# VectorE's share of a step's first dense third, moved ahead of the row maxima in three of four attention mixers

## The chip, the core and the metric

The kernel runs on one core of one Trainium2 chip. The metric is the device time of one execution in microseconds (us): 2855.78 before, the median of three runs (2853.09 to 2857.87). The engines go by their trace names: PE is TensorE (matmuls and transposes), DVE is VectorE, ACT is ScalarE, POOL is GpSimd, and SP issues the weight loads.

## What is computed

Two layers over 640 tokens (512 latent, 128 context) of width 1024. Each layer runs four attention mixers on one normalised input, then a mixture of experts. Cut to what matters here:

```
for l in range(2):
    h = rms_norm(x) * (1 + scale1) + shift1
    u = h @ w_in                                   # queries, keys, values of all mixers
    o = A: softmax(q1 k1) - lam * softmax(q2 k2)   # differential
        B: softmax(q k + bias)                     # neighbourhood, bias table and column mask
        C: softmax(q k + mask, sink logit)         # windowed
        D: softmax(q k)                            # latent attention
    merged = sum_i sigmoid(h @ w_gate[i]) * (o_i @ w_branch[i])
    x = x + gate1 * (merged @ w_out)
    x = x + gate2 * experts(rms_norm(x) ...)       # 16 experts
y = rms_norm(x)
```

All products are computed as three float32r matmuls each (high part by high, high by low, low by high). So ACT writes the high part of every weight chunk (`split_high`, line 1179) and DVE the low part (`split_low`, line 1554: ring minus high, 128x1024).

## The kernel before

Every engine has its own hand-written instruction stream, with semaphores between them; nothing reorders at run time. The change lies in the attention part of a layer, which runs in 80 **units** (a mixer, a head and a tile of 128 query rows) and so in steps 0 to 81. Per layer, mixer D has steps 0 to 19, A 20 to 39, B 40 to 59, C 60 to 79. In B and C two heads make a pair: their scores are computed together in the first head's step.

What a step `ui` does for its unit and the two before it:

- PE: the values product of the group that ended at `ui - 2` (line 969), the scores of `ui` (line 941), the first third of the step's dense work, five transposes of the probabilities of `ui - 1` (`turn`, line 956), the second and the last third.
- DVE: copies out the group of `ui - 2` (`o_out`, lines 1756 and 1763), takes the row maxima of `ui` (the bias or mask of B and C at lines 1842 to 1856, the reduction at 1858, its scaling at 1861 or 1863), does its share of the first third, copies the fifth transposed block of `ui - 1` (line 1871), then the second third, the reciprocal of the row sums (1743) and the last third.
- ACT: in D, B and C its share of the first third, then the exponentials of `ui` (line 1400), then the copy of the transposed probabilities of `ui - 1` (line 1419), the second third, the normalising (1390), the last third. In A the exponentials come ahead of the first third.

The dense work is the rest of the layer's matrix products (`w_in`, `w_gate`, `w_branch`), cut into pieces by `plan_steps` and spread over the three thirds of each step by their columns; `AT[ui][0]` is the first third. `between(work)` on DVE does of it: `gate_mul` (line 1781, a gate times a branch tile that PE has just finished), `split_low`, the low part of a turned mixer output (`turn_o_low`, 1791 and 1794), and the sub-norm of mixer A's output (`subln`, 1804 to 1815). Projection pieces of `w_in` and `w_gate` leave DVE nothing but a low part at their last row tile. DVE runs strictly in this order, and `then(...)` makes it wait for the end of an instruction.

Waits that the steps below use: the scores of the next pair wait for the exponentials of this one (`p_ready`), the values product waits for ACT's copy at line 1419 (`t_act`), a `turn` waits for the normalising (`w_ready`) and for `o_out` (`o_ev`), and a branch tile waits until DVE has read the tile before the last in its PSUM bank (`tile_dve`).

Of the kernel before, what the change touches and what calls it, by code (L numbers as in the profile page):

```python
# [10 lines left out]
ALU = mybir.AluOpType  # L11
ACT = mybir.ActivationFunctionType
AX = mybir.AxisListType


D, L, P = 1024, 2, 128
NS, NP = 512, 128
T = (NS + NP) // P
TS = NS // P
KD = D // P  # L20
GRID_W, HEADS, HD, DQK = 64, 4, 64, 32
# [49 lines left out]
def plan_units():  # L71

    units, passes = [], 0
    for bi, (br, b) in enumerate(BLOCKS):
        order = [(hh, m) for hh in range(1 if br == "D" else 2) for m in range(T)]
        if br != "D":
            order = [(hh, m) for m in range(T) for hh in range(2)]
        for hh, m in order:
            head = b if br == "D" else 2 * b + hh
            if m == T - 1:  # L80
                kb = [5]
            elif br == "C":
                kb = [0] + [1 + j for j in range(max(m - 1, 0), min(m + 2, TS))]
            else:
                kb = [0, 1, 2, 3, 4]
            n = 2 if br == "A" else 1
            if br == "D":
                rows = [(0, DM_)]
            elif br == "A":
                rows = [(64 * hh, 32), (64 * hh + 32, 32)]  # L90
            else:
                rows = [(64 * hh, 64)]
            units.append(dict(bi=bi, br=br, b=b, hh=hh, m=m, head=head, kb=kb, rows=rows,
                              passes=list(range(passes, passes + n))))
            passes += n
    return units, passes


UNITS, N_PASS = plan_units()
N_UNIT = len(UNITS)  # L100
# [3 lines left out]
SCALE = {"A": DQK ** -0.5, "B": HD ** -0.5, "C": HD ** -0.5, "D": DM_ ** -0.5}  # L104
# [143 lines left out]
def chunk_no(l, c):  # L248

    return CH_MOD + l * CH_LAYER + c  # L250
# [54 lines left out]
def hybrid_step(nc, x_prompt, x_sample, cache_diff_k, cache_diff_v, cache_na_k, cache_na_v, cache_swa_k,  # L305
# [7 lines left out]
    with ctx:  # L313
        def sb(name, shape, dt=F32):
            return ctx.enter_context(nc.sbuf_tensor(name, shape, dt))

        def sem(name):
            return ctx.enter_context(nc.semaphore(name))
# [41 lines left out]
        na_tab = att[:, 6656:8448].rearrange("p (h n) -> p h n", h=2)  # L360
# [45 lines left out]
        mask_sw = sb("mask_sw", [P, 2, P])  # L406
        mask_na = sb("mask_na", [P, GRID_W])
# [5 lines left out]
        sink_b = sb("sink_b", [P, HEADS])  # L413
# [19 lines left out]
        mx, negm, sm = st[:, 110:118], st[:, 118:126], st[:, 126:134]  # L433
# [9 lines left out]
        ps = [ctx.enter_context(nc.psum_tensor(f"bank{i}", [P, 1024], F32)) for i in range(4)]  # L443

        def bank(i, a=0, b=NW):
            return ps[i // 2][:, NW * (i % 2) + a:NW * (i % 2) + b]
# [33 lines left out]
        s_full, s_max, p_ready, w_ready = sem("s_full"), sem("s_max"), sem("p_ready"), sem("w_ready")  # L480
# [4 lines left out]
        natab_in = [sem(f"natab_in{i}") for i in range(2)]  # L485
# [1054 lines left out]
        def _(dve):  # L1540
            V = nc.vector
            steps = [0]

            def then(ins):

                steps[0] += 1
                ins.then_inc(dve_step, 1)
                dve.wait_ge(dve_step, steps[0])

            def split_low(g):  # L1550

                dve.wait_ge(high_done, g + 1)
                w = width_of(g)
                V.tensor_tensor(low[:, SLOT[g], :, 0:w], ring[:, SLOT[g], :, 0:w], high[:, HSLOT[g], :, 0:w].bitcast(F32),  # L1554
                                ALU.subtract).then_inc(low_dve, 1)
# [5 lines left out]
            def backwards(ap):  # L1561

                dims = [list(d) for d in ap.ap]
                step, n = dims[-1]
                return bass.AP(ap.tensor, ap.offset + step * (n - 1), dims[:-1] + [[-step, n]])
# [90 lines left out]
            for l in range(L):  # L1656
# [118 lines left out]
                def gate_mul(j, m):  # L1775

                    r = USE["dense", ("B", j), m]
                    dve.wait_ge(tile_act, N_USE["act"] * l + count_of("dense", ("G", j), m))
                    wait_full(dve, l, r)
                    dst = merged[:, m, j % 2 * NW:(j % 2 + 1) * NW] if j < 2 else sig[:, m, :]  # L1780
                    V.scalar_tensor_tensor(out=dst, in0=sig[:, m, :], scalar=1.0, in1=bank_use(r),  # L1781
                                           op0=ALU.add, op1=ALU.mult).then_inc(tile_dve, 1)
# [34 lines left out]
                def between(work):  # L1817
                    for what, *x in work:
                        if what == "dense":
                            pc, m, kq = x  # L1820
                            if pc[0] == "B":
                                gate_mul(pc[1], m)
                            for c in LOWS_AFTER.get(("dense", pc, m, kq), []):
                                split_low(chunk_no(l, c))
                        elif what == "back":
                            back_out(*x)
                        elif what == "oT":
                            turn_o_low(*x)
                        elif what == "on":
                            subln(*x)  # L1830

                for ui in range(N_UNIT + 2):
                    if ui - 2 in ENDS_AT:
                        o_out(ENDS_AT[ui - 2])
                    if ui < N_UNIT:
                        un = UNITS[ui]
                        br, m, w = un["br"], un["m"], len(un["kb"]) * P
                        if br == "B" and m == 0:
                            dve.wait_ge(natab_in[un["hh"]], 32 * (2 * l + un["b"] + 1))
                            tab = na_tab[:, un["hh"], :].rearrange("p (j n) -> p j n", n=GRID_W)  # L1840
                            msk = mask_na[:, :].rearrange("p (o n) -> p o n", o=1).broadcast_to([P, 14, GRID_W])
                            then(V.tensor_tensor(tab, tab, msk, ALU.add))
                        for p in un["passes"]:
                            dve.wait_ge(s_full, N_PASS * l + p + 1)
                            S = ps[p % 2]
                            if br == "B" and m < TS:

                                j0 = (6 - 2 * m) * GRID_W
                                loc = S[:, P:5 * P].rearrange("p (r n) -> p r n", n=GRID_W)
                                then(V.tensor_tensor(loc, loc, backwards(na_tab[:, un["hh"], j0:j0 + 4 * P].rearrange("p (r n) -> p r n", n=GRID_W)), ALU.add))  # L1850
                            if br == "C" and m < TS:

                                if m > 0:
                                    then(V.tensor_tensor(S[:, P:2 * P], S[:, P:2 * P], mask_sw[:, 0, :], ALU.add))
                                if m < TS - 1:
                                    then(V.tensor_tensor(S[:, w - P:w], S[:, w - P:w], mask_sw[:, 1, :], ALU.add))
                            c8 = p % 8
                            then(V.tensor_reduce(mx[:, c8:c8 + 1], S[:, 0:w], AX.X, ALU.max))  # L1858
                            if br == "C":
                                h = un["head"]  # L1860
                                V.tensor_scalar(negm[:, c8:c8 + 1], mx[:, c8:c8 + 1], sink_b[:, h:h + 1], -SCALE[br], ALU.max, ALU.mult).then_inc(s_max, 1)
                            else:
                                V.tensor_scalar(negm[:, c8:c8 + 1], mx[:, c8:c8 + 1], -SCALE[br], None, ALU.mult).then_inc(s_max, 1)  # L1863
                    between(AT[ui][0])
                    if 1 <= ui <= N_UNIT:
                        v = ui - 1
                        if len(UNITS[v]["kb"]) > 4:
                            dve.wait_ge(t_full, N_UNIT * l + v + 1)
                            if GROUPS_BEFORE[v]:
                                dve.wait_ge(o_full, N_GROUP * l + GROUPS_BEFORE[v])  # L1870
                            V.tensor_copy(probT[:, P_SLOT[v], 4 * P:5 * P], bank(6, 0, P)).then_inc(t_dve, 1)
                    between(AT[ui][1])
                    if ui < N_UNIT:
                        if UNITS[ui]["br"] == "A":
                            combine(ui)
                        else:
                            normalise(ui)
                    between(AT[ui][2])
# [482 lines left out]
```

## Time and profile before

| | us |
|---|---|
| time, median of three runs | 2855.78 |
| time of the profiled execution | 2857.31 |
| its span in the trace | 2855.2 |
| PE busy | 2657.4 (93%) |
| DVE busy | 1934.9 (68%) |
| ACT busy | 1627.4 (57%) |
| POOL busy | 457.5 (16%) |
| mean granted clock of PE | 0.975 of full speed |

The attention steps run from about 212 to 708 us of the span in the first layer and from about 1574 to 2069 us in the second. An instruction's row in the trace gives its start, its duration, the engine, the line, the operation, the tiles, and in brackets how long its engine stood idle before it and what ended that. PE's matmuls are pipelined, so their ends overlap the next start.

### The profile page before, as it was taken

The page shows a single profiled execution, that of the slowest core. Times are in us where ns is not written, and L with a number is a line of the kernel's source. Part 1 is how long each engine was busy: PE and PEld are TensorE (multiplying, and loading weights), DVE is VectorE, ACT ScalarE, POOL GpSimd, SP SyncE. Part 2 cuts the span into 40 slices and gives each one's busy share as a digit, 9 for nine tenths or more (in the row PEclk, how much of TensorE's full clock was granted, in tenths as well). Part 3 has the DMA queues.
Part 4 walks back from the last instruction along what each step waited for, and adds up shares of the span by engine and source line. Part 5 has one row for each costly group of instructions (what it writes and reads, how often), then busy time and mean ns, then how long its engine had stood idle before and what let it go on. Part 6 is the DMA issues. An engine that isn't in the chain of part 4 may idle for free.

```text
span 2855.2 us, 40451 instructions
## 1 busy us (share of the span) xinstructions
PE 2657.4 (93%) x13576; PEld 1835.9 (64%) x13576; DVE 1934.9 (68%) x2986; ACT 1627.4 (57%) x2399; POOL 457.5 (16%) x359
## 2 busy tenths in 40 slices
PE   7899899999999999999989889999999799999995
PEld 1387677766774666666658767676677366666663
DVE  7743566444357999999955356643535799999995
ACT  7535445454324777777743554544422477777774
POOL 1030002112311121112013000121231111112111
PEclk9799999999999999999999999999999899999997
DMA  9621112121447999999972111211234599999995
GB/s 365 246 88 35 34 38 73 46 67 45 159 162 279 381 380 378 378 379 382 381 251 79 44 34 38 69 51 46 66 130 171 206 378 376 380 378 382 378 382 183
DMA packets 191183, 593.74 MB, mean 208 GB/s; under 512 B 23628, under 2 KB 33674, under 8 KB 191054
## 3 DMA queue, kind: packets, MB, share of 16 engines
q1 hardware_dynamic: 171646, 527.68, 50.0%
q0 software_dynamic: 19408, 64.37, 7.7%
q8 instruction: 79, 1.29, 0.2%
q14 instruction: 50, 0.41, 0.0%
HBM read 566.73 MB, written 25.23 MB: 207 GB/s over the span
## 4 chain that ended last, share of the span: by engine, by line
PE 77%; DVE 9%; issue 6%; ACT 5%; DMA 3%; POOL 0%; ACTq 0%; SPq 0%; DVEq 0%; POOLq 0%
PE bank L530 22%; PE bank L532 20%; PE bank L531 20%; PE bank L941 4%; PE bank L969 3%; DVE low L1554 2%; ACT high L1179 2%; PE bank L956 2%; DMA ring<-in_w_mod 1%; DVE st L1858 1%; PE bank L725 1%; DMA U<-x_normed,idx_g 1%; DVE sigr L1781 1%; PE bank L795 1%; PE bank L1090 1%
## 5 line engine op out<-in xcount | busy, mean ns | idle before, releaser
L1179 ACT ACTIVATE high<-ring 128x1024 fp32r<-128x1024 f32 (+1 forms) x976 | 1023.3, 1052 | 394.8 <-PE bank L532 363.2
L1994 DVE TENSOR_TENSOR low<-ring,high 128x1024 fp32r<-128x1024 f32 x736 | 880.5, 1220 | 72.6 <-ACT high L1179 70.8
L530 PE MATMUL bank<-high,hT_high 128*128 128x512 f32 (+2 forms) x1280 | 517.2, 404 | 25.4 <-DVE low L1554 9.7
L531 PE MATMUL bank<-low,hT_high 128*128 128x512 f32 (+2 forms) x1280 | 485.3, 379 | 0.0
L532 PE MATMUL bank<-high,hT_low 128*128 128x512 f32 (+2 forms) x1280 | 483.9, 378 | 0.0
L530 PE MATMUL bank<-high,xeT_high 128*80 128x512 f32 x1056 | 418.8, 397 | 5.7 <-issue 3.5
L532 PE MATMUL bank<-high,xeT_low 128*80 128x512 f32 x1056 | 416.8, 395 | 0.0
L531 PE MATMUL bank<-low,xeT_high 128*80 128x512 f32 x1056 | 416.6, 395 | 0.0
L1554 DVE TENSOR_TENSOR low<-ring,high 128x1024 fp32r<-128x1024 f32 (+2 forms) x240 | 286.9, 1215 | 114.0 <-ACT high L1179 112.5
L530 PEld LDWEIGHTS bank<-high,hT_high 128*128 128x128 f32 x1280 | 242.6, 190 | 92.2 <-issue 17.2
L1400 ACT ACTIVATE att<-bank,st 128x640 f32<-128x640 f32 (+3 forms) x200 | 136.4, 682 | 278.7 <-DVE st L1863 220.9
L532 PEld LDWEIGHTS bank<-high,hT_low 128*128 128x128 f32 x1280 | 242.5, 189 | 47.4
L531 PEld LDWEIGHTS bank<-low,hT_high 128*128 128x128 f32 x1280 | 243.5, 190 | 34.5
L530 PEld LDWEIGHTS bank<-high,xeT_high 128*80 128x80 f32 x1056 | 156.8, 148 | 90.5 <-issue 5.4
L532 PEld LDWEIGHTS bank<-high,xeT_low 128*80 128x80 f32 x1056 | 156.6, 148 | 87.4 <-issue 0.9
L531 PEld LDWEIGHTS bank<-low,xeT_high 128*80 128x80 f32 x1056 | 157.0, 149 | 83.0 <-issue 0.9
L530 PE MATMUL bank<-high,hidT_high 128*80 128x512 f32 x480 | 190.0, 396 | 8.9 <-DVE hidT_low L1559 8.9
L1858 DVE TENSOR_REDUCE st<-bank 128x1 f32<-128x640 f32 (+3 forms) x200 | 136.7, 683 | 87.6 <-PE bank L941 85.0
L2274 POOL DMA_INDIRECT x_resid<-oTr,idx_s x32 | 81.6, 2550 | 703.3 <-DVE oTr L1969 659.6
L531 PE MATMUL bank<-low,hidT_high 128*80 128x512 f32 x480 | 189.0, 394 | 0.0
L532 PE MATMUL bank<-high,hidT_low 128*80 128x512 f32 x480 | 188.7, 393 | 0.0
L2242 POOL TENSOR_TENSOR M<-M,sigr 128x512 f32<-128x512 f32 x60 | 102.4, 1726 | 409.6 <-DVE sigr L1781 409.5
(261 smaller groups left out, 3218.3 us busy)
## 6 DMA issues: line engine op xcount, KB each, us to landing
ring<-in_w_e_gate SPq DMA_DIRECT2D x256, 512.0 KB, 6.1
ring<-in_w_e_up SPq DMA_DIRECT2D x256, 512.0 KB, 6.9
ring<-in_w_e_down SPq DMA_DIRECT2D x256, 512.0 KB, 6.3
ring<-in_w_mod SPq DMA_DIRECT2D x64, 512.0 KB, 6.6
ring<-in_w_gate SPq DMA_DIRECT2D x64, 512.0 KB, 4.0
ring<-in_w_in SPq DMA_DIRECT2D x24, 512.0 KB, 4.6
U<-in_w_mod SPq DMA_DIRECT2D x20, 512.0 KB, 5.0
ring<-in_w_branch SPq DMA_DIRECT2D x16, 512.0 KB, 4.4
```

Source lines behind the costliest of these rows:

```text
L530: nc.tensor.matmul(out, lhs[0], rhs_high, start=start, stop=False)
L531: nc.tensor.matmul(out, lhs[0], rhs_low, start=False, stop=False)
L532: return nc.tensor.matmul(out, lhs[1], rhs_high, start=False, stop=stop)
L941: ins = mm(ps[p % 2][:, col:col + w], qT[r0:r0 + rn, b, un["m"] * P:(un["m"] + 1) * P], kT[r0:r0 + rn, b, a:a + w], start=True, stop=True)
L969: ins = mm(bank(6, P, 2 * P)[HD * z:HD * (z + 1), :], v_src(un, kb), pT, start=(i == 0), stop=(i == len(kbs) - 1))
L1179: A(high[:, HSLOT[g], :, 0:w], ring[:, SLOT[g], :, 0:w], ACT.Copy).then_inc(high_done, 1)
L1400: A(prob[:, p % 4, 0:w], ps[p % 2][:, 0:w], ACT.Exp, bias=negm[:, p % 8:p % 8 + 1], scale=SCALE[un["br"]], accum_out=sm[:, p % 8:p % 8 + 1 ...
L1554: V.tensor_tensor(low[:, SLOT[g], :, 0:w], ring[:, SLOT[g], :, 0:w], high[:, HSLOT[g], :, 0:w].bitcast(F32), ALU.subtract).then_inc(low_dv ...
L1858: then(V.tensor_reduce(mx[:, c8:c8 + 1], S[:, 0:w], AX.X, ALU.max))
L1994: V.tensor_tensor(low[:, SLOT[ahead], :, :], ring[:, SLOT[ahead], :, :], high[:, HSLOT[ahead], :, :].bitcast(F32), ALU.subtract).then_inc( ...
L2242: G.tensor_tensor(dst, dst, sig[:, m, :], ALU.add).then_inc(g_add, 1)
L2274: pool.indirect_dma_start(out=x_dram, out_offset=bass.IndirectOffsetOnAxis(ap=idx_s[:, e, 0:1], axis=0), in_=ybuf[0:CAP, e, :], in_offset= ...
```

## The change

On DVE the row maxima become a function `maxima(ui)`. Mixer A calls it where the maxima stood, ahead of the first third. D, B and C call it behind `between(AT[ui][0])`. The body is unchanged, the bias table's mask add at the start of B included. The streams of PE, ACT and SP stay the same, instruction for instruction, as do POOL's but for its line numbers; lines from 1840 on shift by some lines.

```diff
+                def maxima(ui):
+
+                    un = UNITS[ui]
+                    br, m, w = un["br"], un["m"], len(un["kb"]) * P
+                    if br == "B" and m == 0:
+                        dve.wait_ge(natab_in[un["hh"]], 32 * (2 * l + un["b"] + 1))
...
+                        then(V.tensor_tensor(tab, tab, msk, ALU.add))
+                    for p in un["passes"]:
+                        dve.wait_ge(s_full, N_PASS * l + p + 1)
...
                 for ui in range(N_UNIT + 2):
                     if ui - 2 in ENDS_AT:
                         o_out(ENDS_AT[ui - 2])
-                    if ui < N_UNIT:
-                        un = UNITS[ui]
...
+                    if ui < N_UNIT and UNITS[ui]["br"] == "A":
+                        maxima(ui)
                     between(AT[ui][0])
+                    if ui < N_UNIT and UNITS[ui]["br"] != "A":
+                        maxima(ui)
                     if 1 <= ui <= N_UNIT:
                         v = ui - 1
```

Of the 60 steps of D, B and C in a layer, 18 have DVE work in the first third, and only these change: 8 in D; 40 to 44, 47, 48 and 53 to 55 in B; 60 to 62, 69, 70, 78 and 79 in C. Gate products stand there in 40, 41, 54 (two), 61, 69, 70, 78 and 79, the low part of a turned output in 44 and 62, sub-norm work in 42 and 43, and low parts of weights in 8, 40, 42, 47, 48, 53, 55, 60 (two), 69 and 78.

On DVE in step 40, where B begins, before (1771 is the last work of step 39, `M` and `sigr` hold the merged sum and the gate, `att` at line 1842 is B's bias table):

```order
L1771 TENSOR_SCALAR U<-bank,st 128x64 x2
L1842 TENSOR_TENSOR att<-att,mask_na 128x896
L1850 TENSOR_TENSOR bank<-bank,att 128x512
L1858 TENSOR_REDUCE st<-bank 128x1
L1863 TENSOR_SCALAR st<-st 128x1
L1781 SCALAR_TENSOR_TENSOR M<-sigr,bank 128x512
L1554 TENSOR_TENSOR low<-ring,high 128x1024
L1781 SCALAR_TENSOR_TENSOR M<-sigr,bank 128x512
L1554 TENSOR_TENSOR low<-ring,high 128x1024
L1743 RECIPROCAL st<-st 128x1
```

and now:

```order
L1771 TENSOR_SCALAR U<-bank,st 128x64 x2
L1781 SCALAR_TENSOR_TENSOR M<-sigr,bank 128x512
L1554 TENSOR_TENSOR low<-ring,high 128x1024
L1840 TENSOR_TENSOR att<-att,mask_na 128x896
L1848 TENSOR_TENSOR bank<-bank,att 128x512
L1856 TENSOR_REDUCE st<-bank 128x1
L1861 TENSOR_SCALAR st<-st 128x1
L1781 SCALAR_TENSOR_TENSOR M<-sigr,bank 128x512
L1554 TENSOR_TENSOR low<-ring,high 128x1024
L1743 RECIPROCAL st<-st 128x1
```

The first gate product and the low part behind it now stand ahead of the table's mask add, the bias add, the reduction and its scaling.

On DVE in step 43, between the copy at line 1763 and the copy of the fifth block at line 1871, before:

```order
L1763 COPY U<-bank 128x128
L1850 TENSOR_TENSOR bank<-bank,att 128x512
L1858 TENSOR_REDUCE st<-bank 128x1
L1863 TENSOR_SCALAR st<-st 128x1
L1809 RECIPROCAL st<-st 128x20
L1812 TENSOR_TENSOR U<-U,st 128x256
L1813 TENSOR_TENSOR U<-U,sub_b 128x256
L1871 COPY att<-bank 128x128
```

and now:

```order
L1763 COPY U<-bank 128x128
L1809 RECIPROCAL st<-st 128x20
L1812 TENSOR_TENSOR U<-U,st 128x256
L1813 TENSOR_TENSOR U<-U,sub_b 128x256
L1848 TENSOR_TENSOR bank<-bank,att 128x512
L1856 TENSOR_REDUCE st<-bank 128x1
L1861 TENSOR_SCALAR st<-st 128x1
L1877 COPY att<-bank 128x128
```

The reciprocal of mixer A's sub-norm and the multiplications behind it (four, of which two rows are repeats left out here) moved ahead of the maxima.

On DVE in step 62, the first step of C with a turned output, before (1791 is the low part of B's turned output, its second and third stand in the later thirds):

```order
L1854 TENSOR_TENSOR bank<-bank,mask_sw 128x128
L1856 TENSOR_TENSOR bank<-bank,mask_sw 128x128
L1858 TENSOR_REDUCE st<-bank 128x1
L1861 TENSOR_SCALAR st<-st,sink_b 128x1
L1791 TENSOR_TENSOR oT_low<-U,oT_high 128x2x256 x2
L1554 TENSOR_TENSOR low<-ring,high 128x1024
```

and now:

```order
L1791 TENSOR_TENSOR oT_low<-U,oT_high 128x2x256
L1852 TENSOR_TENSOR bank<-bank,mask_sw 128x128
L1854 TENSOR_TENSOR bank<-bank,mask_sw 128x128
L1856 TENSOR_REDUCE st<-bank 128x1
L1859 TENSOR_SCALAR st<-st,sink_b 128x1
L1791 TENSOR_TENSOR oT_low<-U,oT_high 128x2x256
L1554 TENSOR_TENSOR low<-ring,high 128x1024
```

The first of the two low parts moved ahead of the mask adds and the maxima.

## Rows read from the trace of the kernel before

**Rows 1.** PE's waits, 212 to 708 us: total us, times, longest.
```profile
PE bank L941 <- ACT att L1348: 5.3, 2, 3.7
PE bank L956 <- DVE U L1763: 3.4, 3, 2.0
```

**Rows 2.** Timeline of PE, steps 41 and 42.
```profile
442.90 0.44 PE L969 MATMUL bank<-att,U 128*64 128x128 f32 x4
...
445.21 0.73 PE L956 MATMUL bank<-ident,att 128*128 128x128 f32 x5 [0.27 <-DVE oA L1756]
...
448.51 0.33 PE L977 MATMUL bank<-ident,oA 128*128 128x128 f32 x1 [1.17 <-DVE M L1781]
448.81 1.36 PE L941 MATMUL bank<-att 64*128 64x128 f32 x12
```

**Rows 3.** Timeline of DVE, steps 40 and 41.
```profile
436.87 1.08 DVE L1842 TENSOR_TENSOR att<-att,mask_na 128x896 f32<-128x896 f32 x1
438.57 0.70 DVE L1850 TENSOR_TENSOR bank<-bank,att 128x512 f32<-128x512 f32 x1 [0.62 <-PE bank L941]
...
440.25 0.69 DVE L1781 SCALAR_TENSOR_TENSOR M<-sigr,bank 128x512 f32<-128x512 f32 x1
...
441.99 0.68 DVE L1781 SCALAR_TENSOR_TENSOR M<-sigr,bank 128x512 f32<-128x512 f32 x1
```

**Rows 4.** Timeline of ACT, steps 40 and 41.
```profile
441.14 0.27 ACT L1419 ACTIVATE att<-bank 128x128 f32<-128x128 f32 x1
...
447.88 0.79 ACT L1400 ACTIVATE att<-bank,st 128x640 f32<-128x640 f32 x1 [3.13 <-DVE st L1863]
```

**Rows 5.** Timeline of all engines, step 43 and the start of 44.
```profile
459.93 0.28 DVE L1809 RECIPROCAL st<-st 128x20 f32<-128x20 f32 x1
...
461.84 0.28 DVE L1871 COPY att<-bank 128x128 f32<-128x128 f32 x1
...
462.58 1.14 PE L941 MATMUL bank<-att 64*128 64x128 f32 x8
```

**Rows 6.** Timeline of all engines, step 47.
```profile
490.21 0.15 DVE L1863 TENSOR_SCALAR st<-st 128x1 f32<-128x1 f32 x1
...
490.35 2.01 POOL L2083 TENSOR_TENSOR U<-U 128x384 f32<-128x384 f32 x1
...
491.03 0.78 ACT L1400 ACTIVATE att<-bank,st 128x640 f32<-128x640 f32 x1
...
491.62 1.82 DVE L1554 TENSOR_TENSOR low<-ring,high 128x1024 fp32r<-128x1024 f32 x1
...
492.92 0.50 PE L530 MATMUL bank<-high,hT_high 128*128 128x512 f32 x1 [1.02 <-ACT U L1266]
```

**Rows 7.** Timeline of all engines, steps 62 and 63.
```profile
599.09 0.30 DVE L1854 TENSOR_TENSOR bank<-bank,mask_sw 128x128 f32<-128x128 f32 x1 [0.30 <-PE bank L941]
599.30 0.62 ACT L1369 ACTIVATE oT_high<-U 128x512 fp32r<-128x512 f32 x1
...
600.62 0.68 DVE L1791 TENSOR_TENSOR oT_low<-U,oT_high 128x512 fp32r<-128x512 f32 x1
...
606.59 0.63 PE L956 MATMUL bank<-ident,att 128*128 128x128 f32 x4 [0.43 <-DVE U L1763]
```

**Rows 8.** Timeline of all engines, steps 70 and 71.
```profile
650.60 0.30 DVE L1856 TENSOR_TENSOR bank<-bank,mask_sw 128x128 f32<-128x128 f32 x1 [2.36 <-PE bank L941]
...
651.77 0.58 ACT L1400 ACTIVATE att<-bank,st 128x384 f32<-128x384 f32 x1 [2.91 <-DVE st L1861]
...
653.53 0.69 DVE L1781 SCALAR_TENSOR_TENSOR sigr<-sigr,bank 128x512 f32<-128x512 f32 x1 [1.79 <-PE bank L532]
...
655.55 0.44 PE L969 MATMUL bank<-att,U 128*64 128x128 f32 x4
```

**Rows 9.** Windows behind two of PE's waits: busy time (instructions) by engine, PE clock, DMA share.
```profile
583.20:586.50 3.30, 3.30 (x9) 2.65 (x8) 2.63 (x4) 1.06 (x1) 0.00 (x0) 0.50 0.23 53
...
1955.30:1958.60 3.30, 3.30 (x10) 2.54 (x9) 1.67 (x5) 1.38 (x5) 1.68 (x3) 0.50 0.02 5
```

More of the change, by code:

```diff
@@ L1830, in between @@
                             subln(*x)
+                def maxima(ui):
[3 more added lines that the diff above has]
+                        dve.wait_ge(natab_in[un["hh"]], 32 * (2 * l + un["b"] + 1))
+                        tab = na_tab[:, un["hh"], :].rearrange("p (j n) -> p j n", n=GRID_W)
+                        msk = mask_na[:, :].rearrange("p (o n) -> p o n", o=1).broadcast_to([P, 14, GRID_W])
+                        then(V.tensor_tensor(tab, tab, msk, ALU.add))
+                    for p in un["passes"]:
+                        dve.wait_ge(s_full, N_PASS * l + p + 1)
+                        S = ps[p % 2]
+                        if br == "B" and m < TS:
+                            j0 = (6 - 2 * m) * GRID_W
+                            loc = S[:, P:5 * P].rearrange("p (r n) -> p r n", n=GRID_W)
+                            then(V.tensor_tensor(loc, loc, backwards(na_tab[:, un["hh"], j0:j0 + 4 * P].rearrange("p (r n) -> p r n", n=GRID_W)), ALU.add))
+                        if br == "C" and m < TS:
+                            if m > 0:
+                                then(V.tensor_tensor(S[:, P:2 * P], S[:, P:2 * P], mask_sw[:, 0, :], ALU.add))
+                            if m < TS - 1:
+                                then(V.tensor_tensor(S[:, w - P:w], S[:, w - P:w], mask_sw[:, 1, :], ALU.add))
+                        c8 = p % 8
+                        then(V.tensor_reduce(mx[:, c8:c8 + 1], S[:, 0:w], AX.X, ALU.max))
+                        if br == "C":
+                            h = un["head"]
+                            V.tensor_scalar(negm[:, c8:c8 + 1], mx[:, c8:c8 + 1], sink_b[:, h:h + 1], -SCALE[br], ALU.max, ALU.mult).then_inc(s_max, 1)
+                        else:
+                            V.tensor_scalar(negm[:, c8:c8 + 1], mx[:, c8:c8 + 1], -SCALE[br], None, ALU.mult).then_inc(s_max, 1)
                 for ui in range(N_UNIT + 2):
@@ L1834, in _ @@
                         o_out(ENDS_AT[ui - 2])
-                    if ui < N_UNIT:
-                        un = UNITS[ui]
[L1837 to L1863, printed above, removed]
+                    if ui < N_UNIT and UNITS[ui]["br"] == "A":
+                        maxima(ui)
                     between(AT[ui][0])
+                    if ui < N_UNIT and UNITS[ui]["br"] != "A":
+                        maxima(ui)
                     if 1 <= ui <= N_UNIT:
```

## The prediction

> **What bounds the kernel now.** I read the page's busy shares first, then PE's waits, then the timeline of the 18 changed steps, engine by engine. PE is busy 93% of the span, and in the attention steps it hardly stands still: in the list of its waits there, none comes from a row maximum worth naming, and the only entry that ends with a copy by DVE is 3.4 us a layer [rows 1]. So the attention steps cost what PE's instructions cost, plus PE's waits. DVE and ACT have idle time, and shortening it is worth nothing by itself. The question is only whether PE's waits get shorter or longer.
>
> The maxima sit on a chain that PE does meet: maxima on DVE, exponentials on ACT, and then two things. ACT's copy of the previous unit's transposed probabilities stands behind the exponentials, and PE's values product waits for that copy; the next pair's scores wait for the exponentials themselves. In step 42 the scores start at 448.81, 0.14 us after the exponentials of step 41 end (447.88 + 0.79) [rows 2, 4]. There is no slack at that point.
>
> **What moves.** Nothing is added or removed: no instruction, no DMA, no semaphore. On DVE the work of the first third passes ahead of the maxima in 18 steps a layer; SP and POOL are not passed by anything. Where that work is ready before the scores are, DVE's idle time takes it. Where it is not ready, DVE now waits for it with the maxima queued behind. A gate product is never ready early: it needs a branch tile that PE computes after the scores. I go through the steps where this matters, in the first layer, and double the sum.
>
> *Steps 40 to 42.* Before, the bias table's mask add (436.87, 1.08 us) ran while DVE waited for the scores, and the maxima (from the bias add at 438.57 to the next instruction at 440.25: 1.68) while PE computed the branch tile; the gate product then began at 440.25 [rows 3]. It cannot begin much before 440.15, since it began as soon as the maxima were out of its way and the tile had just ended. Now it goes first; it and the low part take 1.74 (440.25 to 441.99 holds one of each), the mask add 1.1, the maxima 1.68: they end at 444.7 instead of 440.25. ACT's copy at line 1419, which began 0.89 after that point (441.14), begins at 445.6 and ends at 445.85 [rows 4]. PE's values product needs it and starts at 445.9, 3.0 late (442.90) [rows 2]. From there to the end of the next branch tile PE takes 2.04 (445.21 less the wait of 0.27, less 442.90), so that tile ends at 447.95. Step 41 repeats the pattern: gate product from 448.05 (0.6), mask add 1.1, maxima 1.7, exponentials 0.8, and 0.14 to the scores: 452.5 instead of 448.81. **3.7 us.** The wait of 1.17 at 448.51, for that same gate product [rows 2], goes away inside this; the wait for the exponentials takes its place, and PE has less to do behind it.
>
> *Step 43.* The sub-norm work waits for a square root by ACT and began at 459.93, right behind the maxima; from there to the copy at 461.84 it takes 1.91 [rows 5]. Ahead of the maxima it can't start earlier. So the maxima (1.7) end at 463.5, the exponentials (0.8) run from 463.6 to 464.4, and the scores of step 44 follow at 464.6 instead of 462.58 [rows 5], on a clock already shifted by the 3.7. **2.0 us.**
>
> *Step 47.* A low part goes ahead of maxima whose scores are long there. Undisturbed it takes 1.1 (1.74 less a gate product's 0.6) [rows 3]. But POOL works at that time, and the low part that began inside one of POOL's additions took 1.82 and ended 1.1 after POOL's end [rows 6]; I take 1.7 for the delay. Maxima ended at 490.36, exponentials began at 491.03: 0.67 is slack. Behind them ACT copies and empties a tile for which PE waits 1.02 at 492.92 [rows 6], so the rest arrives. **1.1 us**; with the undisturbed duration 0.5. The Trainium skill (GPSIMD Engine Reference, Key points) says that POOL shares its SBUF interfaces with VectorE and contends with its instructions that have two SBUF inputs, which a low part has. By that rule the term is 1.1, without it 0.5: 1.2 us over both layers.
>
> *Steps 62 and 63.* The turned low part needs a copy by ACT that ends at 599.92, and takes 0.6; the maxima's first mask add starts at 600.55 instead of 599.09 [rows 7]. From there DVE and ACT hand the exponentials, two more turned parts, the normalising and an output copy to each other, and PE already waits 0.43 for the last of these, at 606.59 [rows 7]. No slack at the end: **1.5 us**.
>
> *Step 70.* The gate product began at 653.53, when its tile was done, and will do so again; 0.6 for it, 1.17 from the mask add to the exponentials (650.60 to 651.77), 0.58 for these, and ACT's sink exponential and copy behind them, some 0.55 (twice the 0.27 of a copy [rows 4]): the copy ends at 656.4, and PE's values product, at 655.55 before, waits for it [rows 8]. **0.9 us.**
>
> *The other steps.* In 8, 42, 48, 53, 55 and 60 low parts or squares fill time in which DVE waits for scores, or the next user of the exponentials comes later than the delay: nothing. In 44, 54, 61, 69, 78 and 79 a gate product or turned part delays maxima whose exponentials PE needs later; in 69 and 78 the sum behind them waits for POOL's additions anyway. Nothing, but if that cover fails, each costs at most a gate product, 0.6: 6 x 0.6 x 2 = 7 us. No gain is hidden here, since PE waits for none of the low parts that come earlier.
>
> *PE's clock.* The new waits of PE are 2.9, 2.0, 2.0 and 1.9 us a layer (at 443, 450, 463, and 606 with the 0.43 in it). Among PE's waits of this length now, 1.6 (5.3 less 3.7) and 2.0 [rows 1], one in each layer was followed by a stretch at half clock, 0.50 of full, that is 1.2 GHz: the two stretches of 3.30 us in which PE was busy throughout [rows 9]. Each costs half of itself, 1.65. The other two were not. I take half of the eight new waits: 4 x 1.65 = 6.6; none and all (13.2) are the bounds.
>
> **Sum.** 3.7 + 2.0 + 1.1 + 1.5 + 0.9 = 9.2 a layer, 18.4 in all, and 6.6 for the clock: 25.0 on the profiled execution's 2857.31. That execution lies 1.5 above the median, so 2855.8 + 25.0 = **2880.8 us**. Everything after the attention steps starts from their end, so I see nothing that gives it back.
>
> **The rivals.**
> - *Faster.* DVE's earlier gate products let the output copies at line 1763 come earlier. If all waits for them went (3.4 a layer) and the 1.17 too [rows 1, 2], with no new one, the gain is 2 x 4.6 = 9.2: 2846.6. For it: these waits are DVE's. Against: in front of those copies DVE itself waits for PE's tiles, which don't come earlier. It decides by PE's wait for the values product of step 41: if it stays near zero, this rival holds.
> - *No change.* The waits are absorbed: ACT's copies and exponentials have more slack than I read. 2855.8. Against: 0.14 us between exponentials and scores in step 42, and 0.43 of wait in step 63. A weak form is that the change does not do what it says; it does so in only 18 of 60 steps, as the order shows, but these are the ones priced.
> - *Slower still.* All eight waits draw half clock for more than one such stretch, and the cover in the other steps fails: 18.4 + 13.2 + 7 = 38.6, some 2894 and above.
>
> **How the numbers follow.** Forecast 0.82, no change 0.10, faster 0.04, slower still 0.04. The low end is the 18.4 with a third and more of it hidden and full clock, 2855.8 + 10 = 2866; the high end is all bounds together, 2894. That leaves out the two small rivals and no change, and a little of the forecast: about 0.2. What a measurement of this kernel can tell from no change is about 0.2%, 5.7 us. Slower by more than that: 0.82 + 0.04 and a little of the weak form, 0.87; within it 0.09; faster 0.04.
>
> **What would show it.** In the changed kernel PE's values product of step 41 and the scores of steps 42 and 44 must show waits of 2 us and more, ended by ACT's copy (line 1419) and exponentials (line 1400); the wait of 1.17 for the gate product must be gone; the turn of step 63 must wait some 2 us for DVE's copy at line 1763. PE's busy time grows only if half clock grows. The prediction is wrong if PE's waits in the attention steps stay within 5 us a layer of what they were, or if a later stage gives time back.

## The result, and the profile after

The changed kernel takes 2874.7 us (median of four runs, 2872.12 to 2878.54) beside 2854.44 for the kernel before on the same chip (four runs): slower, with a ratio of 1.0065 [1.0052, 1.0079]. Run again later (`e10_change_again` below) the ratio was 1.0068 [1.0050, 1.0086]. The first profiled execution took 2877.05, 19.7 more than that of before; its span is 2875.0 and PE's mean granted clock 0.972 where it was 0.975.

PE's waits from 212 to 720 us (first layer; what PE waited for, total us, times, longest), to be read beside [rows 1]:

```profile
PE bank L969 <- ACT att L1419: 9.0, 9, 3.0
PE bank L941 <- ACT att L1348: 4.9, 2, 3.3
...
PE bank L530 <- ACT U L1266: 4.4, 4, 2.0
PE bank L941 <- ACT att L1400: 3.4, 3, 1.8
PE bank L530 <- DVE low L1554: 3.4, 2, 1.9
PE bank L956 <- DVE U L1763: 3.0, 3, 2.0
```

The waits that grew most are for ACT's copies of transposed probabilities (line 1419, 4.0 before in the same stretch) and its exponentials (line 1400, 0.8 before); behind them come a tile copy by ACT (line 1266, 3.5 before) and DVE's low parts (1.9 before). ACT itself does nothing more: it is late because DVE is. The wait for DVE's output copies at line 1763, which the faster rival lived on, went from 3.4 to 3.0 only.

DVE in steps 40 and 41 of the changed kernel (timeline), beside [rows 3]:

```profile
439.21 0.69 DVE L1781 SCALAR_TENSOR_TENSOR M<-sigr,bank 128x512 f32<-128x512 f32 x1 [3.21 <-PE bank L532]
439.82 1.22 DVE L1554 TENSOR_TENSOR low<-ring,high 128x1024 fp32r<-128x1024 f32 x1
440.95 1.09 DVE L1840 TENSOR_TENSOR att<-att,mask_na 128x896 f32<-128x896 f32 x1
442.07 0.70 DVE L1848 TENSOR_TENSOR bank<-bank,att 128x512 f32<-128x512 f32 x1
...
447.97 0.69 DVE L1781 SCALAR_TENSOR_TENSOR M<-sigr,bank 128x512 f32<-128x512 f32 x1 [1.14 <-PE bank L532]
448.58 1.08 DVE L1840 TENSOR_TENSOR att<-att,mask_na 128x896 f32<-128x896 f32 x1
```

and PE behind it, steps 41, 42 and 44 of the first layer, then of the second, beside [rows 2]:

```profile
444.96 0.44 PE L969 MATMUL bank<-att,U 128*64 128x128 f32 x4 [2.97 <-ACT att L1419]
...
452.42 1.28 PE L941 MATMUL bank<-att 64*128 64x128 f32 x6 [1.80 <-ACT att L1400]
...
468.67 1.14 PE L941 MATMUL bank<-att 64*128 64x128 f32 x8 [0.83 <-ACT att L1400]
...
1819.75 0.44 PE L969 MATMUL bank<-att,U 128*64 128x128 f32 x4 [2.97 <-ACT att L1419]
...
1826.56 1.14 PE L941 MATMUL bank<-att 64*128 64x128 f32 x8 [1.14 <-ACT att L1400]
...
1842.33 1.14 PE L941 MATMUL bank<-att 64*128 64x128 f32 x8 [1.93 <-ACT att L1400]
```

DVE now sits idle 3.21 us for the branch tile with the maxima queued behind it; before, the mask add and the maxima stood in that idle time. The maxima of step 40 end at 443.82 here (443.67 and 0.15 for their last row), and only then can ACT's exponentials and the copy behind them follow. The wait of 1.17 for the gate product is gone, and the one for the exponentials has come in its place.

To see where the time went, each trace was aligned at the scores of each step: the start of that row less the start of the same row before. The table gives how much this delay grew between two steps; between the other steps it is within 0.12, except where half clock came or was missing (up to 2.4 between two steps).

| growth of the delay, us | 40 to 42 | 42 to 44 | 46 to 50 | 62 to 64 | 70 to 72 |
|---|---|---|---|---|---|
| predicted, without the clock | 3.7 | 2.0 | 1.1 | 1.5 | 0.9 |
| change, layer 1 | 4.56 | 2.48 | 2.46 | 1.53 | 0.98 |
| change, layer 2 | 3.90 | 2.00 | 0.52 | 1.54 | 0.54 |
| change again, layer 1 | 4.61 | 2.48 | 2.43 | 1.50 | 0.95 |
| change again, layer 2 | 4.31 | 1.99 | 0.51 | 1.54 | -0.55 |
| only 40 to 43 (e2), layer 1 | 4.00 | 2.00 | 0 | 0 | -0.07 |
| only 40 to 43 (e2), layer 2 | 3.68 | 1.99 | 0 | 0.02 | -1.47 |
| table ahead (e4), layer 1 | 2.23 | 1.99 | 0.93 | 1.51 | -0.16 |
| table ahead (e4), layer 2 | 2.23 | 2.00 | 0.52 | 1.54 | 0.56 |
| all but 40 to 43 (e3), layer 1 | 0 | 0 | 2.46 | 1.49 | 0.81 |
| all but 40 to 43 (e3), layer 2 | 0 | -0.03 | 0.51 | 1.52 | -0.72 |
| only 62 (e8), layer 1 | 0 | -0.02 | 0 | 1.50 | -1.14 |
| only 62 (e8), layer 2 | 0 | -0.02 | 0.01 | 1.54 | -0.51 |

The change costs 12.1 us in the attention steps of the first layer and 8.5 in the second, 20.6 in all. That the whole execution grew by 0.9 less is not time given back: PE reaches the first attention step 0.9 earlier already, ahead of which the change does nothing. PE's waits in the attention steps (those over 0.1) grew by 7.6 us in the first layer, from 35.6 to 43.2, and by 7.4 in the second; the rest of the 20.6 is PE's own work, which takes longer under half clock. Negative numbers at step 70 are a half-clock stretch of the kernel before, behind its wait of 3.66 there, that was shorter or missing in that execution.

### The profile page after: what moved, and what is told of

Read it like the earlier page. It is cut to its first block, busy times and chain, and to the rows that moved or that the text cites. A ratio compares the mean times of both kernels' runs of the same rounds, so it can differ in the third digit from the quotient of the medians.

```text
span 2875.0 us, 40453 instructions
## 1 busy us (share of the span) xinstructions
PE 2663.8 (93%) x13576; PEld 1837.6 (64%) x13576; DVE 1936.5 (67%) x2986; ACT 1626.9 (57%) x2399; POOL 456.6 (16%) x359
## 4 chain that ended last, share of the span: by engine, by line
PE 76%; DVE 9%; issue 6%; ACT 6%; DMA 3%; POOL 0%; ACTq 0%; SPq 0%; DVEq 0%; POOLq 0%
PE bank L530 21%; PE bank L532 20%; PE bank L531 20%; PE bank L941 4%; PE bank L969 3%; ACT high L1179 2%; DVE low L1554 2%; PE bank L956 2%; DVE st L1856 1%; DMA ring<-in_w_mod 1%; PE bank L725 1%; DMA U<-x_normed,idx_g 1%; PE bank L1090 1%; PE bank L1128 1%; DVE sigr L1781 1%
```

## The experiments

**One part at a time.** Four kernels move the maxima only in some of the steps; the two conditions in the loop are all that differs from the change. Here they are for e1_lows_only; e2 has (40, 41, 42, 43), e3 the other 14 moved steps, e8 (62,) in their place:

```diff
-                    if ui < N_UNIT and UNITS[ui]["br"] == "A":
+                    if ui < N_UNIT and ui not in (8, 47, 48, 53, 55, 60):
                         maxima(ui)
                     between(AT[ui][0])
-                    if ui < N_UNIT and UNITS[ui]["br"] != "A":
+                    if ui < N_UNIT and ui in (8, 47, 48, 53, 55, 60):
                         maxima(ui)
```

> The change in the six steps 8, 47, 48, 53, 55 and 60 alone, where DVE's early work is a low part or a square that waits for nothing. Theory (cost arises only where the maxima's exponentials are on PE's path): five of the six cost nothing, step 47 costs 0.5 to 1.1 us a layer and one half-clock stretch may follow it, so +1 to +4 us over the kernel before; in the trace PE's wait at the tile ended by ACT's U (line 1266) near 500 grows to some 2 us and no other wait of PE in the attention steps grows. Rival (any work of DVE ahead of the maxima costs its own length): six pieces of 0.5 to 1.2 us, two layers, +8 to +11 us. Rival (these moves are the good part of the change): below the kernel before by 3 us or more.

Measured: ratio 1.0004 [0.9995, 1.0013]. PE's wait at step 47's tile went from 1.02 [rows 6] to 1.97 in the first layer and to 1.55 in the second, and no other wait of the attention steps grew by 0.1. Six pieces a layer ahead of the maxima cost 1.5 us of waiting in both layers together; the rival that counts each in full is out, and so is the one that expected a gain of 3 us.

e2_steps_40_43:

> The change in steps 40 to 43 alone. Theory: 3.7 + 2.0 = 5.7 us a layer, 11.4 in both, and half-clock stretches behind the new waits of 1.5 to 2 us each, so +11 to +16 us, two thirds of the whole change; PE's values product of step 41 waits 3.0 for ACT's copy (line 1419), the scores of step 42 wait 1.8 for the exponentials, the wait of 1.17 for the gate product is gone. Rival (the loss is spread evenly over the 18 moved steps): 4 of 18, +4.5 us. Rival (the wait for the gate product that goes away pays for the new ones): within 3 us of the kernel before.

Measured: ratio 1.0045 [1.0032, 1.0058], 12.9 us of 2856.13. PE in the second layer, where this execution had full clock from step 40 to 44:

```profile
1817.32 0.44 PE L969 MATMUL bank<-att,U 128*64 128x128 f32 x4 [2.95 <-ACT att L1419]
...
1823.89 1.36 PE L941 MATMUL bank<-att 64*128 64x128 f32 x12 [2.32 <-ACT att L1400]
...
1839.65 2.51 PE L941 MATMUL bank<-att 64*128 64x128 f32 x12 [1.95 <-ACT att L1400]
```

Two thirds of the loss come from four of the 18 steps, and the two terms are 3.68 and 1.99 where the clock leaves them alone. The interval, 9.1 to 16.6 us, excludes both rivals.

e3_all_but_40_43:

> The change in the 14 moved steps other than 40 to 43. Theory: steps 47, 62 and 70 cost 1.1 + 1.5 + 0.9 = 3.5 us a layer, 7 in both, the eleven others nothing, and the clock may add up to 3 or take up to 2: +5 to +10 us. With the kernel that changes only steps 40 to 43 it sums to the whole change within 3 us. Rival (spread evenly): 14 of 18, +16 us. Rival (the loss of steps 40 to 43 comes back later in the whole change, or the two parts add to more than the whole): the sum of the two parts differs from the whole change by 5 us or more.

Measured: ratio 1.0028 [1.0018, 1.0037], 8.0 us. Together with e2 that is 20.9, beside 18.6 and 19.4 for the whole change by its two ratios: the parts add up within the 3 us by these figures, though their intervals together leave some 6 us open. The trace is sharper: the whole-clock terms in the table are the same whether a part moves alone or with the rest, and nothing is given back later. The spread over all 18 steps, 16 us for this part, is out.

e8_step_62:

> The change in step 62 alone. Theory: 1.5 us a layer, +3, with up to two half-clock stretches of 1.65 less or more. Which wait of PE carries it: in the changed kernel it was the tile of the next third, which waits for DVE's low part (line 1554), near 614 us, 1.45 long, and not the turn of step 63 that waits for DVE's copy (line 1763), which stayed at 0.4. If that is the step's own doing it shows here too, at the same place; if it came from the shifts of the steps ahead, the turn of step 63 waits some 1.9 here. Rival (the turned low part costs nothing, and the 1.5 came from steps 54 to 61): within 1 us of the kernel before.

Measured: ratio 1.0003 [0.9994, 1.0012]; 3 us is inside that interval, and so is nothing. The trace decides: the delay grows by 1.50 and 1.54 from step 62 to 64. In the trace of this kernel PE waits, near steps 62 and 63,

```profile
607.86 0.50 PE L530 MATMUL bank<-high,hT_high 128*128 128x512 f32 x1 [1.43 <-DVE low L1554]
609.94 0.63 PE L956 MATMUL bank<-ident,att 128*128 128x128 f32 x4 [0.44 <-DVE U L1763]
```

as in the whole change (DVE, ACT and PE, same steps):

```profile
610.91 0.69 ACT L1400 ACTIVATE att<-bank,st 128x512 f32<-128x512 f32 x1 [2.59 <-DVE st L1859]
...
612.14 0.62 ACT L1369 ACTIVATE oT_high<-U 128x512 fp32r<-128x512 f32 x1
...
612.80 0.69 DVE L1791 TENSOR_TENSOR oT_low<-U,oT_high 128x512 fp32r<-128x512 f32 x1 [1.93 <-ACT oT_high L1369]
613.41 1.22 DVE L1554 TENSOR_TENSOR low<-ring,high 128x1024 fp32r<-128x1024 f32 x1
...
614.68 0.50 PE L530 MATMUL bank<-high,hT_high 128*128 128x512 f32 x1 [1.45 <-DVE low L1554]
```

The delayed exponentials hold up ACT's next turned part behind them, DVE waits 1.93 for that part, and the weight's low part queued behind it on DVE is what PE then waits for. The turn of step 63 comes later by the same amount, so its own wait stays at 0.44, as it was (0.43 in [rows 7]).

**Shortening the chain.** e4_table_ahead is the whole change with one piece kept where it was: `table(ui)` is the bias table's mask add of steps 40 and 41, taken out of `maxima`.

```diff
+                    if ui < N_UNIT:
+                        table(ui)
                     between(AT[ui][0])
                     if ui < N_UNIT and UNITS[ui]["br"] != "A":
                         maxima(ui)
```

> The whole change, but in steps 40 and 41 the bias table's mask add (1.08 us) stays ahead of the first third, where DVE waits for scores and tiles anyway. Theory (what delays PE is the length of DVE's chain from the tile that feeds the gate product to the end of the maxima): that chain is 1.1 shorter twice a layer, so 4.4 us below the changed kernel in all, +14 to +18 over the kernel before; PE's values product of step 41 waits 1.9 instead of 3.0. Rival (the delay is set by when the gate product can start and end, not by what stands behind it): no difference from the changed kernel, +20.

Measured: ratio 1.0063 [1.0045, 1.0081], which separates neither theory from the other. In the trace the term of steps 40 to 42 is 2.23 in both layers, 1.45 below the 3.68 of e2, not 2.2. The first mask add gives its whole 1.1 (PE's wait of 2.95 is 1.85 here); the second gives a third of that. The trace of e2 shows why: ahead of the gate product of step 41 DVE had only 0.26 us of idle time; in e4 the mask add stands there and pushes the gate product back. First e2, then e4:

```profile
1819.44 0.69 DVE L1781 SCALAR_TENSOR_TENSOR M<-sigr,bank 128x512 f32<-128x512 f32 x1 [0.26 <-PE bank L532]
```

```profile
1814.21 0.29 DVE L1756 COPY oA<-bank 128x128 f32<-128x128 f32 x1
1814.42 1.08 DVE L1840 TENSOR_TENSOR att<-att,mask_na 128x896 f32<-128x896 f32 x1
1815.54 0.69 DVE L1781 SCALAR_TENSOR_TENSOR M<-sigr,bank 128x512 f32<-128x512 f32 x1
```

So in the trace the theory that the chain's length on DVE is the price holds, and "where DVE waits anyway" was wrong for step 41.

**The slack by itself.** Two kernels keep the order of before and add three subtractions on DVE, of a scratch tile, ahead of the maxima of four steps (e6 has (41, 43, 51, 53) in place of the four shown):

```diff
+                    if ui in (45, 49, 57, 71):
+                        for _ in range(3):
+                            then(V.tensor_tensor(sqs[:, :], sqs[:, :], sqs[:, :], ALU.subtract))
                     if ui < N_UNIT:
                         un = UNITS[ui]
```

> The kernel before with three subtractions added on DVE (256 columns each, some 1.4 us together, a scratch tile that nothing reads there) ahead of the maxima of steps 45, 49, 57 and 71. In the trace of before the exponentials of these steps end 2.1 to 4.9 us before PE's scores need them. Theory (a delay of the maxima costs what it exceeds that slack by): 0, within 2 us. Rival (DVE's time ahead of maxima costs its length wherever it stands): 4 x 1.4 x 2 = 11 us.

Measured: ratio 1.0008 [0.9997, 1.0019], and in the trace the delay grows by less than 0.1 at all of steps 45, 49 and 57 in both layers. What was added cost nothing there. At step 71 the delay changed by 0.38 and -1.11, together with the half-clock stretch just ahead of it, so the sum tells nothing there; PE's wait for the exponentials at the scores of step 72 went from none to 0.19 in both layers, so the slack of 2.13 read for that step was not quite enough. The rival's 11 us are out.

> The same three subtractions ahead of the maxima of steps 41, 43, 51 and 53 instead. There the exponentials end 0.14, 0.57, 0.89 and 0.98 us before the scores that need them. Theory: 1.4 less the slack, 1.3 + 0.8 + 0.5 + 0.4 = 3.0 a layer, +6 us, and up to two half-clock stretches of 1.65 each: +5 to +10. Rival (DVE's idle time ahead of the maxima takes the pad, since the maxima wait for scores anyway): 0, within 2 us. Rival (costs its length): +11.

Measured: ratio 1.0044 [1.0032, 1.0057], 12.6 us by it and 8.2 by the medians (2862.92 and 2854.73). The time alone would also allow the rival that counts every pad in full, 11 us; the trace does not. In the trace the delay grows by 4.7 a layer from step 40 to 56, of which 1.5 stand from step 42 to 44, where PE had half clock behind its longer wait in both layers (0.50 from 445.3 to 448.7, and from 1810.7 to 1814.1). So the sum without the clock, 3.2 a layer, is the theory's, but its terms are not: 1.38 at step 41, 0.15 at 43, 0.64 at 51 and 1.00 at 53, where 1.3, 0.8, 0.5 and 0.4 were expected. PE's waits there, and ACT in step 43:

```profile
444.76 0.33 PE L977 MATMUL bank<-ident,oA 128*128 128x128 f32 x1 [2.54 <-DVE M L1781]
...
541.09 0.50 PE L530 MATMUL bank<-high,oT_high 128*128 128x512 f32 x1 [1.28 <-DVE sigr L1781]
```

```profile
457.10 1.28 ACT L1400 ACT_TABLE_LOAD   x1
458.96 0.79 ACT L1400 ACTIVATE att<-bank,st 128x640 f32<-128x640 f32 x1 [0.57 <-DVE st L1866]
```

At steps 41 and 53 the pad is paid by the gate product behind the maxima on the same engine, for which PE waited already (1.17 in [rows 2]); the slack up to the exponentials was the wrong one to look at. At 43 the exponentials waited for ACT's table load, not for the maxima, so most of the pad fell into that time: here they start 0.57 after the load has ended. In the kernel before, the maxima had ended at 459.85 and the load held the exponentials until 461.21, 1.36 later:

```profile
459.91 1.28 ACT L1400 ACT_TABLE_LOAD   x1
461.21 0.80 ACT L1400 ACTIVATE att<-bank,st 128x640 f32<-128x640 f32 x1
```

PE, too, came 1.5 later there by the half clock, which left the pad more room.

**The other direction.** If PE's waits are the time, taking one away must give it back. The longest of before is that of step 70 for ACT's copies at line 1348 (3.7 in [rows 1]), which stand behind the normalising on ACT. e7_early_prep:

```diff
+                    late = ui in (59, 69)
-                    if ui < N_UNIT and UNITS[ui]["br"] != "A":
+                    if ui < N_UNIT and UNITS[ui]["br"] != "A" and not late:
                         normalise(ui)
                     between(AT[ui][2])
+                    if late:
+                        normalise(ui)
```

> The kernel before, with ACT doing the last third of steps 59 and 69 (its copies of the next mixer's prepared tiles) ahead of its normalising instead of behind it. Theory (PE's waits in the attention steps are the time): the two waits of PE for ACT's copy at line 1348, 3.66 and 1.64 us, shrink by 2 to 3 a layer, and with them the half-clock stretch behind the longer one: 6 to 12 us below the kernel before. Rival (normalising is itself late for the transposes that need it): the wait moves to the copy at line 1763 or 1419, and the time is the same within 3 us or longer.

Measured: ratio 0.9989 [0.9978, 1.0000], 3 us and less than expected; the time alone does not exclude no gain. The wait of step 70 fell to 0.86, which gave 2.8 a layer, but a wait of 1.25 for a gate product appeared behind it, so some 1.5 a layer are left, and the wait of step 60 stayed at 1.64:

```profile
578.94 0.93 PE L941 MATMUL bank<-att 64*128 64x128 f32 x8 [1.64 <-ACT att L1348]
...
643.53 0.93 PE L941 MATMUL bank<-att 64*128 64x128 f32 x8 [0.86 <-ACT att L1348]
645.71 0.79 PE L530 MATMUL bank<-high,oT_high 128*128 128x512 f32 x1 [1.25 <-DVE sigr L1784]
```

In step 59 it was a weight's high part that stood ahead of the copies. e9_early_prep_2 puts it behind them:

```diff
-                    between(AT[ui][2])
+                    between(AT[ui][2][::-1] if ui == 59 else AT[ui][2])
                     if late:
                         normalise(ui)
```

> The kernel before, with ACT's last third of steps 59 and 69 ahead of its normalising as in e7_early_prep, and in step 59 the copies of the prepared tile ahead of the weight's high part as well. In e7_early_prep the wait of step 70 went from 3.66 to 0.86, but that of step 60 stayed at 1.64, because a high part of 1.05 us stood between the tile and its copies. Theory (what stands ahead of the copies on ACT is the wait): the wait of step 60 shrinks to 0.7 to 0.9, which is some 0.8 a layer more than e7_early_prep, 7 to 9 us below the kernel before in all, clock aside. Rival (the high part is then late for the product that needs it): the wait comes back behind step 60 at a tile of the branch product, and the time is that of e7_early_prep.

Measured: 2847.86 us beside 2857.77, ratio 0.9963 [0.9946, 0.9980]: faster than both kernels.

```profile
575.41 0.93 PE L941 MATMUL bank<-att 64*128 64x128 f32 x8 [0.85 <-ACT att L1348]
```

The delay falls by 0.8 at step 60 in both layers, and by 1.55 more from 60 to 62, where the kernel before had a half-clock stretch and this one has none. Clock aside, the two waits less the new one of 1.25 give (0.79 + 2.79 - 1.25) x 2 = 4.7 us of the 9.9 by the medians. How much of the rest is half clock that did not come is not shown: the profiled execution was the fastest of six, 2838.49, and the others may have had such stretches. Windows of before behind the first wait and at the second, then of e9 (stretch, its length, busy time and instructions of PE, its weight loads, DVE, ACT and POOL, PE's granted clock, DMA share and GB/s):

```profile
583.10:586.50 3.40, 3.40 (x9) 2.69 (x9) 2.73 (x4) 1.06 (x1) 0.00 (x0) 0.50 0.24 59
648.00:651.40 3.40, 2.48 (x10) 1.74 (x11) 1.00 (x3) 0.83 (x3) 1.26 (x1) 0.50 0.00 0
```

```profile
575.40:578.80 3.40, 3.39 (x19) 2.61 (x20) 2.36 (x5) 2.11 (x3) 0.00 (x0) 1.00 0.64 227
638.40:641.80 3.40, 2.09 (x13) 1.51 (x14) 3.13 (x7) 0.55 (x3) 2.50 (x2) 1.00 0.00 0
```

**The clock.** e10_change_again is the changed kernel without any edit.

> The changed kernel as it is, profiled and timed again, to see whether the half-clock stretches belong to the waits. In its first profile the stretches at half clock in the attention steps behind step 40 came to ten units of 3.4 us in both layers together, four more than in the kernel before, three of them in the first layer behind the new waits. Theory of the prediction (half of the new waits draw such a stretch): they stand at the same waits again, and the time is 19 to 21 above the kernel before. Rival (where they fall is not settled by a single wait; only the delays of the steps are the kernel's own): some are elsewhere or gone, the delays of the steps without them are again 3.7 to 4.0 and 2.0 (steps 40 to 44), 0.5 (47), 1.5 (62), 0.5 to 1.0 (70) a layer, 17 to 18 in all, and single runs scatter by several us around that.

Measured: ratio 1.0068 [1.0050, 1.0086]. The rival falls on the place of the four added stretches: they stand at the same waits again, at a granted clock of 0.50 of full speed, 1.2 GHz (windows of the changed kernel, then of its second profile). It holds in one place: behind step 70 of the second layer 6.8 us at half clock became 3.4.

```profile
445.80:449.20 3.40, 3.40 (x13) 2.70 (x12) 2.19 (x6) 0.71 (x1) 0.00 (x0) 0.50 0.02 5
452.60:456.00 3.40, 3.40 (x15) 2.40 (x15) 2.44 (x6) 1.91 (x3) 0.00 (x0) 0.50 0.25 96
500.40:503.80 3.40, 3.40 (x12) 2.23 (x11) 2.36 (x3) 1.45 (x3) 3.24 (x3) 0.50 0.30 111
1821.40:1824.80 3.40, 3.40 (x12) 2.67 (x11) 2.84 (x5) 0.00 (x0) 0.00 (x0) 0.50 0.00 0
```

```profile
442.30:445.70 3.40, 3.40 (x12) 2.78 (x11) 2.14 (x6) 0.78 (x1) 0.00 (x0) 0.50 0.02 5
449.20:452.60 3.40, 3.40 (x15) 2.40 (x16) 2.44 (x6) 1.92 (x3) 0.00 (x0) 0.51 0.25 98
496.90:500.30 3.40, 3.40 (x12) 2.23 (x11) 2.29 (x3) 1.57 (x3) 3.24 (x3) 0.51 0.32 119
1817.90:1821.30 3.40, 3.40 (x12) 2.77 (x11) 2.40 (x7) 0.42 (x1) 0.00 (x0) 0.50 0.00 0
```

A wait does not settle it alone, though: in e2 the same wait of 2.95 at 1817.32 was followed by full clock:

```profile
1817.30:1820.70 3.40, 3.38 (x19) 2.51 (x20) 3.07 (x8) 0.83 (x1) 0.00 (x0) 1.00 0.00 0
```

## Why the prediction was right, and where it missed

The direction and the size held: 2880.8 was forecast, with a range from 2866 to 2894, and 2874.7 and 2876.04 were measured. By its steps:

- **Steps 40 to 42** (3.7): 3.68 in e2's second layer, 3.9 to 4.6 where half clock was added. The waits named in advance are there, 2.97 for line 1419 as foreseen. Those of the scores of steps 42 and 44, for line 1400, were to be 2 us and more and are smaller: 1.80 and 0.83 in the first layer, 1.14 and 1.93 in the second. Confirmed by e2 and e4.
- **Step 43** (2.0): 1.99 and 2.00 wherever the clock was whole.
- **Step 47** (1.1, or 0.5 undisturbed): both came true, one in each layer. PE's wait grew by 0.95 in the first and 0.52 in the second. The low part took 1.64 and 1.21, where 1.22 is its length undisturbed (439.82), beside POOL's operations that were stretched too (first layer, then second):

```profile
494.72 1.64 DVE L1554 TENSOR_TENSOR low<-ring,high 128x1024 fp32r<-128x1024 f32 x1
...
495.36 1.88 POOL L2088 TENSOR_TENSOR U<-U,rope 128x384 f32<-128x384 f32 x1
...
1867.84 2.23 POOL L2085 TENSOR_TENSOR U<-U,rope 128x192 f32<-128x192 f32 x2
...
1868.39 1.21 DVE L1554 TENSOR_TENSOR low<-ring,high 128x1024 fp32r<-128x1024 f32 x1
...
1870.15 1.01 POOL L2088 TENSOR_TENSOR U<-U,rope 128x384 f32<-128x384 f32 x1
```

  In the first layer both lose (POOL's 1.88 is 1.01 in the second), in the second POOL alone (its 2.23 is 1.27 at 494.00 in the first). The Trainium skill (GPSIMD Engine Reference, Key points) says that POOL shares its SBUF interfaces with VectorE and contends with its instructions that have two SBUF inputs; these rows agree. The mis-sized part was to take 1.1 for both layers: over the two waits 2.2 were foreseen and 1.47 came.
- **Steps 62 and 63** (1.5): 1.50 to 1.54 in every kernel that moved step 62. The size held and the path did not: the prediction had the turn of step 63 wait 2 us for DVE's copy at line 1763. That wait stayed at 0.42. PE is held earlier, by the weight's low part behind the second turned part.
- **Step 70** (0.9): 0.98 and 0.54 in the first profile of the change, where the clock there was as before. The copy was waited for as named (1.10 and 0.84 at line 969). The wait for line 1348 ahead of step 70 shrank from 3.66 to 3.31, but that only took back 0.28 that PE had lost just before it (at 655.34).
- **The other steps** (nothing, 7 at most): 0.12 at step 54, in both layers. The cover held.
- **The clock** (6.6): this is the term that was mis-sized. The number of added stretches was guessed, four more in the attention steps in the first profile, and that it came out is partly luck: of the eight waits named for it three drew one (444.96, 452.42 and 1819.75); the fourth came at step 47. But they cost 3.2 together: the 20.6 measured less 17.4, the sum of the terms at whole clock (3.7 + 2.0 + 0.95 + 0.1 + 1.5 + 0.9 and 3.7 + 2.0 + 0.5 + 0.1 + 1.5 + 0.5). A stretch was priced at half its length, 1.65, as where PE never stands still behind it. Here the next wait takes a part: with the half clock the scores of step 42 wait 1.80 and those of 44 0.83, without it 2.32 and 1.95 in e2.

The terms without the clock were 18.4 in the prediction and are 17.4 in the trace; the clock was 6.6 and is about 3. That is most of the 4.8 to 6.1 by which the forecast was too high. PE's waits grew by 7.6 and 7.4 us a layer, beyond the 5 within which the prediction would have called itself wrong. The faster rival fails at its own point of decision: PE's values product of step 41 waits 2.97, not zero.

## What to carry to other kernels

In an engine's fixed order, work that waits for another engine must not stand ahead of work that this other engine, or a third, will need first: idle time of DVE cost nothing here until the maxima were queued behind it. Ask of a moved piece not only how much slack the next user has, but all users of everything queued behind it; the pads cost nothing, a part or nearly their whole length by which of these users had slack. And the same reading finds gains: PE's longest wait named the engine, and moving two late copies on ACT ahead of other work there gave 0.4%.

## What the runs showed of the hardware

Half-clock stretches of PE recur at nearly all the same waits when the same kernel runs again (30.6 us of them in the attention steps after 34.0 in the first profile), yet the wait for line 1419 drew one in the changed kernel's second layer (2.97 us) and none in e2's (2.95). With two waits of 3.66 and 1.64 shortened to 0.86 and 0.85, e9's profiled execution had none in the attention steps, while e7, with waits of 1.64, 0.86 and 1.25, kept some. A wait of 2.04 for the copy at line 1763 is in both: in e7 half clock began behind it in both layers (590.58 and 1948.12), in e9 in neither (587.04 and 1942.07). What beyond the wait's length decides this stays open.
